# Row maxima of the next two attention jobs put ahead of the scaling of the current two, in a two-block transformer kernel

## The chip, the cores and the metric

The kernel runs on 1 core of one Trainium2 chip. The metric is the device time of one execution in microseconds (us). The kernel before takes 1802.4 us, the median of 3 runs that lie between 1797.99 and 1802.79 us. The profiled execution took 1802.4 us, and its span (from the first to the last recorded instruction) is 1800.6 us.

## The reference

Two transformer blocks of two layers each work on 256 tokens of width 1024, everything in float32. What matters here are the four attention stages between the matrix products. In all of them a head computes scores, a softmax over the keys and a weighted sum of values:

```python
def masked_softmax(s, mask):
    s = jnp.where(mask, s.astype(jnp.float32), NEG_INF)
    m = jnp.max(s, axis=-1, keepdims=True)
    p = jnp.where(mask, jnp.exp(s - m), 0.0)
    return p / jnp.maximum(jnp.sum(p, axis=-1, keepdims=True), TINY)
...
s = jnp.einsum('bqhd,bkhd->bhqk', qb, k, preferred_element_type=jnp.float32) * scale
p = masked_softmax(s, key_pos[None, :] <= q_pos[:, None])
return jnp.einsum('bhqk,bkhd->bqhd', p.astype(v.dtype), v)
```

- First block, layer 0 ("mla"): 8 causal heads of width 96, beside a gated linear attention.
- First block, layer 1 ("nsa"): 16 heads, each with two causal softmaxes over the 256 keys (selected blocks and window, which at this length both cover all earlier keys) and one over 15 compressed keys, mixed by three gates.
- Second block, both layers ("sec0", "sec1"): 16 heads, not causal: 6 grouped-query heads, 6 heads of a dilated window (a table of log-counts is added to the scores), 4 heads of a neighbourhood window with a bias. The three kinds are then normalised apart.

A feed-forward sublayer stands before and after the mixer in the first block, and behind it in the second. Those and the projections are plain matrix products with a gate.

## The kernel before, in words

Every engine has its own program, written out in order, and they meet only in semaphores. TensorE (PE) multiplies and transposes, VectorE (DVE) and ScalarE (ACT) read the products from PSUM banks, SyncE streams 255 weight units of 1 MB, and GpSimd (POOL) does small pieces. A float32 weight is split in two parts (`w_hi` by ACT, L1054; `w_lo` by DVE, L1356), and each product takes three matmuls. The feed-forward and projection phases are bound by those matmuls.

In an attention stage the unit of work is a job: one head (for nsa, one head of one branch) with all 256 queries, as two tiles of 128. Two jobs make a duo, numbered m. mla has 4 duos, nsa 16, sec0 and sec1 8 each, 36 in all. For each duo:

- PE `scores(m)` (L718; the causal mask is added by L725, the neighbourhood bias by L729) writes two of the four score banks. It waits until the exponentials of duo m-2 have read them.
- DVE `maxima` (L1511 for causal jobs, L1514 for the others, after L1508 adds the dilation table) writes the negative row maxima `negmax`.
- ACT `exponentials` (L1178) writes `prob` and the row sums.
- DVE `scale` (reciprocal L1531, products L1539, or L1536 with the gate for nsa) divides by the sums.
- PE `turn_p(m)` (L739) transposes `prob`; it waits for `p_scaled` of each of its two jobs.
- ACT `evac` (L1188) copies the transposed rows to `KT`.
- PE `values(m)` (L758 for the compressed part of nsa, L767, L769 or L772) multiplies them with the values.
- ACT copies a finished pair of heads (L1262, L1265, L1268), DVE makes its low part in mla and nsa (L1523), PE sums squares in sec (`square_sums`, L783), and DVE turns these into means (`kind_mean`, L1608 and L1610).

PE's order in a stage is the loop at L786 to L798: `scores(0)`, then for each m `scores(m + 1)`, `turn_p(m)`, `values(m - 1)`, and in sec from m = 3 `square_sums(m - 3)`. ACT's order is the loop at L1190: exponentials of duo m, evacuation of duo m-1, pair output of m-2. DVE's order is the loop at L1542 to L1553, the one that the change touches. In sec the duos 0 to 2 are the grouped-query heads, 3 to 5 the dilated ones, 6 and 7 those with the bias.

Of the kernel before, what the change touches and what calls it, by code (L numbers as in the profile page):

```python
# [189 lines left out]
def build(nc, stream, consts, gains, conv, x, positions, pos_rows, cmp_w1, cmp_w2, final_gain, gla_gain,  # L190
          gla_a2, gla_ba, q_gain2, k_gain2, rpb2, out):
    ctx = ExitStack()
    with ctx:
# [52 lines left out]
        def const(name):  # L246
            return cst[:, C[name][0]:C[name][1]]
# [114 lines left out]
        def pair_done(stage, m):  # L362

            n = JOBS_PER_PAIR[stage] // 2
            return m // n if m >= 0 and m % n == n - 1 else None

        def n_duos(stage):
            return len(heads[stage]) // 2
# [53 lines left out]
        def ncols(job, qt):  # L422
            return P if job["causal"] and qt == 0 else S
# [5 lines left out]
        def p_of(i, qt, lo, hi):  # L429
            return prob[:, i % 4 * 512 + qt * 256 + lo:i % 4 * 512 + qt * 256 + hi]  # L430
# [910 lines left out]
        def _(dve):  # L1341
            own = [0]

            def link(ins):

                own[0] += 1
                ins.then_inc(dve_own, 1)
                dve.wait_ge(dve_own, own[0])
# [150 lines left out]
            def attention(stage):  # L1499
                jobs, j0 = heads[stage], JOB0[stage]  # L1500

                def maxima(i):
                    if i >= len(jobs):
                        return
                    dve.wait_ge(s_done, j0 + i + 1)
                    b, job = bank[S_BANKS[i % 4]], jobs[i]
                    if "dil" in job:
                        link(dve.tensor_tensor(b[:, :], b[:, :], const("dil"), ALU.add))  # L1508
                    if job["causal"]:
                        for qt in range(NT):  # L1510
                            ins = dve.tensor_reduce(negmax[:, i % 4, qt:qt + 1], b[:, qt * S:qt * S + ncols(job, qt)],  # L1511
                                                    X_AXIS, ALU.max, negate=True)
                    else:
                        ins = dve.tensor_reduce(negmax[:, i % 4, :], b[:, :].rearrange("p (q s) -> p q s", q=2),  # L1514
                                                X_AXIS, ALU.max, negate=True)
                    ins.then_inc(nm_done, 1)

                def lo_part(pair):
                    if pair is None or stage[:3] == "sec":
                        return  # L1520
                    place = pair + (4 if stage == "mla" else 0)
                    dve.wait_ge(xth, 8 * TURN["m0" if stage == "mla" else "m1"] + place + 1)
                    dve.tensor_tensor(xt_lo[:, place, :], bank[4 + pair % 2][:, 0:S], xt_hi[:, place, :].bitcast(F32),  # L1523
                                      ALU.subtract).then_inc(xtl, 1)

                def scale(i):

                    if i >= len(jobs):
                        return
                    dve.wait_ge(exp_done, 2 * (j0 + i + 1))  # L1530
                    link(dve.reciprocal(rsum[:, i % 4, :], sums[:, i % 4, :]))  # L1531
                    for qt in range(NT):
                        v = p_of(i, qt, 0, ncols(jobs[i], qt))
                        if stage == "nsa":
                            c = 3 * jobs[i]["head"] + 1 + i // 2 % 2
                            ins = dve.tensor_scalar(v, v, rsum[:, i % 4, qt:qt + 1], gate[:, qt, c:c + 1], ALU.mult,  # L1536
                                                    ALU.mult)
                        else:
                            ins = dve.tensor_scalar(v, v, rsum[:, i % 4, qt:qt + 1], None, ALU.mult)  # L1539
                    ins.then_inc(p_scaled, 1)  # L1540

                maxima(0)  # L1542
                maxima(1)
                for m in range(n_duos(stage)):
                    scale(2 * m)
                    scale(2 * m + 1)
                    maxima(2 * m + 2)
                    maxima(2 * m + 3)
                    lo_part(pair_done(stage, m - 2))
                    if stage[:3] == "sec" and m == 6:  # L1550
                        kind_mean(int(stage[3]), 0)
                for m in (n_duos(stage) - 2, n_duos(stage) - 1):
                    lo_part(pair_done(stage, m))  # L1553
# [50 lines left out]
            def kind_mean(l, kind):  # L1604

                dve.wait_ge(o_sum, 8 * l + (3, 6, 8)[kind])
                dst = o_rs[:, kind * S:(kind + 1) * S]
                link(dve.tensor_scalar(dst, bank[5 if kind < 2 else 6][:, 0:S], 1.0 / (384, 384, 256)[kind], EPS,  # L1608
                                       ALU.mult, ALU.add))
                dve.reciprocal(dst, dst).then_inc(e_m, 1)  # L1610
# [172 lines left out]
            for k in range(4):  # L1783
                dve.wait_ge(xth, 8 * TURN["m0"] + 2 * (k // 2) + 2)
                dve.tensor_tensor(xt_lo[:, k, :], bank[4 + k // 2][:, (k % 2) * S:(k % 2 + 1) * S],
                                  xt_hi[:, k, :].bitcast(F32), ALU.subtract).then_inc(xtl, 1)
            feature_major("mla")
            attention("mla")
            mix_out(0)
            norm(2)  # L1790
# [3 lines left out]
            norm(4)  # L1794
            project(U["nsa_in"], NSA_BLOCKS, nsa_rotate, nsa_step)
            attention("nsa")
            mix_out(1)
            norm(5)
# [10 lines left out]
            for l in range(2):  # L1809
                norm(6 + 2 * l)  # L1810
                project(U[f"sec_in{l}"], SEC_BLOCKS, lambda c: sec_rms(l, c))
                feature_major(f"sec{l}")
                attention(f"sec{l}")

                kind_mean(l, 1)

                def scale(place):
                    g = G_OUT + 8 * l + out_tile(2, place)
                    kind = kind_of(place)
                    dve.wait_ge(e_mr, 2 * l + (1 if kind < 2 else 2))  # L1820
                    dve.scalar_tensor_tensor(o_t[:, place, :], o_t[:, place, :], gcol[:, g:g + 1],
                                             o_rs[:, kind * S:(kind + 1) * S], ALU.mult, ALU.mult).then_inc(o_scaled, 1)

                scale(0)
                for place in range(KD):
                    if place == 2:
                        kind_mean(l, 2)
                    if place + 1 < KD:
                        scale(place + 1)
                    dve.wait_ge(xth, 8 * TURN[f"m{2 + l}"] + place + 1)  # L1830
                    dve.tensor_tensor(xt_lo[:, place, :], o_t[:, place, :], xt_hi[:, place, :].bitcast(F32),
                                      ALU.subtract).then_inc(xtl, 1)
                mix_out(2 + l)
                norm(7 + 2 * l)
                ffn(4 + l)
# [174 lines left out]
```

## Time and profile before

| | |
|---|---|
| median of 3 runs | 1802.4 us |
| profiled execution | 1802.4 us, span 1800.6 us |
| PE matmuls, busy | 1683.3 us (93%) |
| PE weight loads, busy | 1526.4 us (85%) |
| DVE busy | 1024.3 us (57%) |
| ACT busy | 844.1 us (47%) |
| POOL busy | 152.2 us (8%) |
| mean granted clock of PE | 0.971 of full |

Busy times are averages over stages of different kinds. The attention stages are short: mla runs from about 303 to 321 us of the span, nsa from 826 to 885, sec0 from 1186 to 1232 and sec1 from 1530 to 1577. A timeline row gives the start in us, the busy time in us (of a merged row the time from the first start to the last end), the engine, the line, the operation, output<-inputs with shapes, the count, and in brackets the idle time of the engine before it with what ended it. "x8" for scores are 8 matmul passes of one duo, four of 128 and four of 256 columns in the causal stages. The end of a matmul is modelled, so the time between two starts is the better measure on PE.

### The profile page before, as it was taken

What the parts mean: (1) busy time and instruction counts of PE and PEld (TensorE: products, weight loads), DVE (VectorE), ACT (ScalarE), POOL (GpSimd) and SP (SyncE); (2) the same over time, 40 slices, a digit from 0 to 9 for tenths busy, and PEclk for the clock granted to TensorE, in tenths of its full rate; (3) what the DMA queues carried; (4) which work ended last, traced back from release to release, by engine and by line L of the source; (5) the groups of instructions that cost most, each with busy time, mean ns of one, the idle gap of its engine ahead of it and who ended that gap; (6) DMA issues with size and microseconds to landing.
All of it is one profiled execution on the core that took longest, in us unless ns stands there. A gap on an engine that the chain in (4) does not pass through costs nothing.

```text
span 1800.6 us, 28794 instructions
## 1 busy us (share of the span) xinstructions
PE 1683.3 (93%) x11689; PEld 1526.4 (85%) x11689; DVE 1024.3 (57%) x1303; ACT 844.1 (47%) x1185; POOL 152.2 (8%) x190
## 2 busy tenths in 40 slices
PE   7999997899999999998999998968999997899998
PEld 7999885799989999886689997946999987579997
DVE  6444555544455444668654445675655566666654
ACT  5344465444435443436544444564544454644443
POOL 0000011000000000230000002530000038000000
PEclk9999997999999999999999999989999998999999
DMA  7555441355545555432045555511545564025452
GB/s 267 187 186 187 162 153 61 133 194 186 186 164 188 185 181 181 154 118 71 25 176 187 183 179 139 201 48 47 187 166 197 182 180 163 1 100 190 177 188 92
DMA packets 40546, 276.85 MB, mean 154 GB/s; under 512 B 5505, under 2 KB 6290, under 8 KB 7570
## 3 DMA queue, kind: packets, MB, share of 16 engines
q1 hardware_dynamic: 39010, 271.00, 42.5%
q0 software_dynamic: 1456, 4.72, 1.7%
q8 instruction: 58, 0.95, 0.2%
q14 instruction: 22, 0.18, 0.0%
HBM read 274.65 MB, written 1.05 MB: 153 GB/s over the span
## 4 chain that ended last, share of the span: by engine, by line
PE 80%; DVE 9%; ACT 5%; POOL 3%; issue 2%; DMA 0%; SPq 0%; POOLq 0%; DVEq 0%; ACTq 0%
PE bank L661 19%; PE bank L642 14%; PE bank L644 14%; PE bank L643 14%; PE bank L622 5%; PE bank L573 3%; PE bank L574 3%; PE bank L575 3%; DVE w_lo L1356 2%; ACT prob L1178 1%; POOL proj L500 1%; ACT work L1064 1%; DVE prob L1536 1%; PE bank L718 1%; ACT w_hi L1054 1%
## 5 line engine op out<-in xcount | busy, mean ns | idle before, releaser
L1356 DVE TENSOR_TENSOR w_lo<-raw,w_hi 128x2048 fp32r<-128x2048 f32 x255 | 587.4, 2308 | 533.9 <-ACT w_hi L1054 533.2
L1054 ACT ACTIVATE w_hi<-raw 128x2048 fp32r<-128x2048 f32 x255 | 487.3, 1917 | 552.2 <-PE bank L644 404.0
L642 PE MATMUL bank<-xt_hi,w_hi 128*128 128x256 f32 x2112 | 599.8, 284 | 5.7 <-DVE xt_lo L1388 5.7
L644 PE MATMUL bank<-xt_hi,w_lo 128*128 128x256 f32 x2112 | 598.2, 283 | 0.0
L643 PE MATMUL bank<-xt_lo,w_hi 128*128 128x256 f32 x2112 | 598.1, 283 | 0.0
L642 PEld LDWEIGHTS bank<-xt_hi,w_hi 128*128 128x128 f32 x2112 | 405.6, 192 | 9.4 <-issue 5.0
L643 PEld LDWEIGHTS bank<-xt_lo,w_hi 128*128 128x128 f32 x2112 | 405.7, 192 | 2.5
L644 PEld LDWEIGHTS bank<-xt_hi,w_lo 128*128 128x128 f32 x2112 | 405.7, 192 | 0.0
L661 PE MATMUL bank<-w_hi,h_hi 128*128 128x512 f32 x528 | 208.3, 395 | 0.2
L661 PE MATMUL bank<-w_hi,h_lo 128*128 128x512 f32 x528 | 208.5, 395 | 0.0
L661 PE MATMUL bank<-w_lo,h_hi 128*128 128x512 f32 x528 | 208.2, 394 | 0.0
L573 PE MATMUL bank<-w_hi,xt_hi 128*128 128x256 f32 (+1 forms) x608 | 174.5, 287 | 2.3 <-DVE xt_lo L1388 2.3
L574 PE MATMUL bank<-w_lo,xt_hi 128*128 128x256 f32 (+1 forms) x608 | 172.9, 284 | 0.0
L575 PE MATMUL bank<-w_hi,xt_lo 128*128 128x256 f32 (+1 forms) x608 | 172.7, 284 | 0.0
L1848 POOL TENSOR_TENSOR rstd<-ms,neg_half 128x1 f32<-128x1 f32 (+2 forms) x24 | 14.8, 618 | 1322.1 <-DVE ms L1367 1270.0
L573 PEld LDWEIGHTS bank<-w_hi,xt_hi 128*128 128x128 f32 x608 | 117.7, 194 | 3.8 <-issue 3.8
L661 PEld LDWEIGHTS bank<-w_hi,h_lo 128*128 128x128 f32 x528 | 99.4, 188 | 23.1
L661 PEld LDWEIGHTS bank<-w_hi,h_hi 128*128 128x128 f32 x528 | 99.7, 189 | 21.5 <-issue 1.0
L574 PEld LDWEIGHTS bank<-w_lo,xt_hi 128*128 128x128 f32 x608 | 117.8, 194 | 0.0
L575 PEld LDWEIGHTS bank<-w_hi,xt_lo 128*128 128x128 f32 x608 | 117.6, 193 | 0.0
L661 PEld LDWEIGHTS bank<-w_lo,h_hi 128*128 128x128 f32 x528 | 99.5, 188 | 20.5
L1134 ACT ACTIVATE h_hi<-QT 128x512 fp32r<-128x512 f32 x66 | 41.7, 632 | 115.7 <-DVE QT L1467 115.7
(301 smaller groups left out, 1635.2 us busy)
## 6 DMA issues: line engine op xcount, KB each, us to landing
raw<-in_stream SPq DMA_DIRECT2D x255, 1024.0 KB, 4.9
work<-in_rpb POOLq DMA_DIRECT2D x32, 64.0 KB, 3.7
X<-in_x SPq DMA_DIRECT2D x2, 512.0 KB, 4.0
prob<-in_cmp_w POOLq DMA_DIRECT2D x1, 1024.0 KB, 5.3
O<-in_cmp_w POOLq DMA_DIRECT2D x1, 1024.0 KB, 7.0
out<-X SPq DMA_DIRECT2D x1, 1024.0 KB, 4.0
cst<-in_consts SPq DMA_DIRECT2D x1, 776.0 KB, 5.9
O<-in_final_gain POOLq DMA_DIRECT2D x1, 512.0 KB, 4.2
```

What stands on the lines that cost most here:

```text
L500: lnk(eng.tensor_tensor(head_view(c1, m1), head_view(c1, m1), g, ALU.mult))
L573: pe.matmul(dst, xt_hi[:, k, tok], w_hi[:, sl, cols], start=(k == 0), stop=False)
L574: pe.matmul(dst, xt_hi[:, k, tok], w_lo[:, sl, cols], start=False, stop=False)
L575: ins = pe.matmul(dst, xt_lo[:, k, tok], w_hi[:, sl, cols], start=False, stop=(k == KD - 1))
L622: ins = pe.matmul(bank[2 * t + half][:, :], lhs[:, k, tok], w[:, sl, cols], start=(k == 0 and lhs is xt_hi and w is w_hi), stop=(k == KD - ...
L642: pe.matmul(o, w_hi[:, sl, cols], xt_hi[:, k, :], start=(k == 0), stop=False)
L643: pe.matmul(o, w_hi[:, sl, cols], xt_lo[:, k, :], start=False, stop=False)
L644: ins = pe.matmul(o, w_lo[:, sl, cols], xt_hi[:, k, :], start=False, stop=(k == KD - 1))
L661: ins = pe.matmul(bank[4 + 2 * t + half][:, :], lhs[:, s % 2, tok], w[:, sl, cols], start=(s == 0 and j == 0 and lhs is h_hi and w is w_hi ...
L1054: act.activation(w_hi[:, sl, :], raw[:, sl, :], ACT.Copy).then_inc(hi_done, 1)
L1134: act.activation(h_hi[:, par, :], h_f, ACT.Copy).then_inc(hh_done, 1)
L1356: dve.tensor_tensor(w_lo[:, sl, :], raw[:, sl, :], w_hi[:, sl, :].bitcast(F32), ALU.subtract).then_inc(lo_done, 1)
```

## The change: maxima ahead of scale in the loop

In DVE's attention loop the two calls that take the maxima of duo m+1 stand now before the two calls that scale duo m, instead of behind them:

```diff
                 maxima(0)
                 maxima(1)
                 for m in range(n_duos(stage)):
+                    maxima(2 * m + 2)
+                    maxima(2 * m + 3)
                     scale(2 * m)
                     scale(2 * m + 1)
-                    maxima(2 * m + 2)
-                    maxima(2 * m + 3)
                     lo_part(pair_done(stage, m - 2))
                     if stage[:3] == "sec" and m == 6:
                         kind_mean(int(stage[3]), 0)
```

`maxima(i)` and `scale(i)` wait as before: the first for `s_done` of its job (set by PE at the end of its scores), the second for `exp_done` (set by ACT). Nothing else is changed, and the programs of PE, ACT, POOL and SyncE keep the order that they had.

DVE at the start of nsa, before; L1511 are the causal maxima (4 instructions a duo), L1531 and L1536 the scaling, one L1531 for each job:

```order
L1511 TENSOR_REDUCE negmax<-bank 128x1 x4
L1531 RECIPROCAL rsum<-sums 128x2
L1536 TENSOR_SCALAR prob<-prob,rsum,gate 128x128
L1536 TENSOR_SCALAR prob<-prob,rsum,gate 128x256
L1531 RECIPROCAL rsum<-sums 128x2
L1536 TENSOR_SCALAR prob<-prob,rsum,gate 128x128
L1536 TENSOR_SCALAR prob<-prob,rsum,gate 128x256
L1511 TENSOR_REDUCE negmax<-bank 128x1 x4
```

The same place after the change:

```order
L1511 TENSOR_REDUCE negmax<-bank 128x1 x8
L1531 RECIPROCAL rsum<-sums 128x2
L1536 TENSOR_SCALAR prob<-prob,rsum,gate 128x128
L1536 TENSOR_SCALAR prob<-prob,rsum,gate 128x256
L1531 RECIPROCAL rsum<-sums 128x2
L1536 TENSOR_SCALAR prob<-prob,rsum,gate 128x128
L1536 TENSOR_SCALAR prob<-prob,rsum,gate 128x256
L1511 TENSOR_REDUCE negmax<-bank 128x1 x4
```

The maxima of duos 0 and 1 now stand together at the start, and from there on the row of four maxima between two scalings is that of the duo after the next one: behind the scaling of duo 0 stood the maxima of duo 1, now those of duo 2.

PE in the middle of nsa, the same before and after; L718 and L725 are the scores of a duo, L739 the transposes of the duo before it, L758, L767 and L769 the values of the duo before that:

```order
L718 MATMUL bank<-QT 128x128 x2
L718 MATMUL bank<-QT 128x256 x2
L725 MATMUL bank<-causal_b,ident_b 128x2x128 x2
L739 MATMUL bank<-cst,prob 128x128 x6
L758 MATMUL bank<-work,KT 64x256 x2
L767 MATMUL bank<-KT,proj 64x256 x2
L769 MATMUL bank<-KT,proj 64x128 x2
L718 MATMUL bank<-QT 128x128 x2
```

The scores of a duo stand behind the transposes of the duo two before it, and nothing on PE has moved.

## Rows read from the trace of the kernel before

**Rows 1.** ScalarE's waits before L1178 over the whole span: releaser, us, times
```profile
  DVE negmax L1514: 19.7, 22
  DVE negmax L1511: 17.9, 20
```

**Rows 2.** Timeline of VectorE in nsa: two starts of maxima, scaling between them
```profile
846.29 1.15 DVE L1511 TENSOR_REDUCE negmax<-bank 128x1 f32<-128x128 f32 x4
...
847.89 0.17 DVE L1531 RECIPROCAL rsum<-sums 128x2 f32<-128x2 f32 x1 [0.45 <-ACT prob L1178]
...
849.48 1.15 DVE L1511 TENSOR_REDUCE negmax<-bank 128x1 f32<-128x128 f32 x4
```

**Rows 3.** Timeline of TensorE in nsa: values, then scores, of two duos
```profile
846.91 0.65 PE L767 MATMUL bank<-KT,proj 128*64 128x256 f32 x4
...
847.71 0.93 PE L718 MATMUL bank<-QT 64*128 64x128 f32 x8
...
850.10 0.65 PE L758 MATMUL bank<-work,KT 128*64 128x256 f32 x4
...
851.33 0.93 PE L718 MATMUL bank<-QT 64*128 64x128 f32 x8
```

**Rows 4.** Timeline in nsa: scores, and maxima that waited for them
```profile
838.74 0.93 PE L718 MATMUL bank<-QT 64*128 64x128 f32 x8
...
839.91 1.15 DVE L1511 TENSOR_REDUCE negmax<-bank 128x1 f32<-128x128 f32 x4 [1.41 <-PE bank L725]
```

**Rows 5.** Windows in nsa: us, busy (count) by engine, PEclk, DMA share, GB/s
```profile
841.00:881.00 40.00, 37.34 (x320) 22.87 (x314) 35.18 (x132) 33.14 (x135) 0.00 (x0) 1.00 0.01 1
```

**Rows 6.** Timeline of mla: maxima, next scores, next maxima
```profile
308.30 1.14 DVE L1511 TENSOR_REDUCE negmax<-bank 128x1 f32<-128x128 f32 x4
...
308.82 1.48 PE L718 MATMUL bank<-QT 96*128 96x128 f32 x8
...
311.36 1.15 DVE L1511 TENSOR_REDUCE negmax<-bank 128x1 f32<-128x128 f32 x4
```

**Rows 7.** Timeline of sec0: first scaling and the maxima behind it
```profile
1189.59 0.17 DVE L1531 RECIPROCAL rsum<-sums 128x2 f32<-128x2 f32 x1 [0.49 <-ACT prob L1178]
...
1191.23 1.28 DVE L1514 TENSOR_REDUCE negmax<-bank 128x2 f32<-128x512 f32 x2
```

**Rows 8.** Timeline of sec0, TensorE: values, square sums, scores of one duo
```profile
1203.54 0.65 PE L767 MATMUL bank<-KT,proj 128*64 128x256 f32 x4
...
1204.56 0.70 PE L783 MATMUL bank<-work,cst 128*128 128x256 f32 x2
...
1205.19 1.13 PE L718 MATMUL bank<-QT 64*128 64x256 f32 x8
```

**Rows 9.** Timeline of sec0, VectorE: from the dilated maxima to the scaling
```profile
1207.19 0.69 DVE L1508 TENSOR_TENSOR bank<-bank,cst 128x512 f32<-128x512 f32 x1
...
1209.86 0.15 DVE L1531 RECIPROCAL rsum<-sums 128x2 f32<-128x2 f32 x1
```

**Rows 10.** Timeline of sec0: scores with bias, last maxima, first mean
```profile
1215.26 1.14 PE L718 MATMUL bank<-QT 64*128 64x256 f32 x8
...
1217.49 0.69 DVE L1514 TENSOR_REDUCE negmax<-bank 128x2 f32<-128x512 f32 x1 [2.00 <-PE bank L729]
...
1218.96 0.41 DVE L1608 TENSOR_SCALAR work<-bank 128x256 f32<-128x256 f32 x1
```

**Rows 11.** Windows around the start of nsa, columns as in Rows 5
```profile
822.00:826.00 4.00, 1.64 (x17) 1.43 (x18) 3.93 (x6) 2.51 (x2) 0.00 (x0) 1.00 0.50 162
...
828.00:831.00 3.00, 0.07 (x1) 0.00 (x0) 2.51 (x8) 1.48 (x7) 0.00 (x0) 1.00 0.30 55
...
832.00:838.00 6.00, 5.80 (x27) 3.74 (x29) 4.95 (x20) 4.19 (x18) 0.00 (x0) 0.50 0.21 87
```

**Rows 12.** Timeline of TensorE in nsa at the low clock
```profile
833.03 1.65 PE L718 MATMUL bank<-QT 64*128 64x128 f32 x8
...
836.44 1.12 PE L758 MATMUL bank<-work,KT 128*64 128x256 f32 x4
```

## The prediction

> **What bounds the kernel now.** I read the page first: TensorE is busy for 93% of the span, but nearly all of that is feed-forward and projections, which the change doesn't touch. It touches only VectorE's order in the four attention stages, so I went to the waits on both sides of it. Over the span ScalarE's exponentials wait for the row maxima 42 times, 37.6 us in all [rows 1]. That is what an earlier maximum could remove.
>
> The timeline of nsa shows why. A turn of the loop (one duo) takes 3.19 us, from one start of maxima to the next [rows 2]. VectorE fills 2.74 of it (1.15 maxima, 1.59 scaling) and stands 0.45 idle until the first job's exponentials are done. So the bound is a ring of VectorE and ScalarE: maxima, exponentials of one job, scaling, next maxima. TensorE runs beside it. The maxima practically never wait for scores, since the scores of duo m+1 are multiplied while duo m is being scaled. That cover is what has to be watched.
>
> **What the change moves.** No instruction is added or removed. Per turn, 4 maxima (2 in sec, with 2 table additions in the dilated duos) move ahead of 6 scaling instructions. The stage has now this ring, from the order of the two programs:
>
> - TensorE issues the scores of duo m+2 behind the transposes of duo m (PE order: scores(m+1), transposes(m), values(m-1), scores(m+2)).
> - The transposes of duo m wait for the scaling of duo m.
> - The maxima of duo m+2 wait for the scores of m+2, and the scaling of m+1 now stands behind them on VectorE.
> - The transposes of m+1 wait for that scaling.
>
> Before, scaling of m+1 stood ahead of the maxima of m+2 and needed only exponentials, which ran while TensorE did scores. Now scaling m+1 can't start before scores m+2, and scores m+2 can't start before scaling m has ended. Transposes, values and scores on TensorE and maxima and scaling on VectorE come one after the other. ScalarE is not in the ring any more: the exponentials of m+1, released before duo m was scaled, are done by the time their scaling comes up, and so is the evacuation that the values wait for. The low part of a finished pair (L1523) falls into VectorE's new idle time and costs nothing.
>
> **A turn of nsa, at full clock.** Maxima 1.15 and scaling of both jobs 1.59 [rows 2]. From the point where the second job is scaled and VectorE is free to the point where TensorE is through with that job's transposes and issues the next group: 0.52 (308.30 to 308.82) [rows 6]. Values 0.80 (846.91 to 847.71) for one duo and 1.23 (850.10 to 851.33) for the next, which has the compressed part [rows 3]. Scores to the start of their maxima 1.17 (838.74 to 839.91), a case in which VectorE did wait for them [rows 4]. Together 4.43 + values, on average 5.4 us instead of 3.19.
>
> The maxima of duos 2 to 15 are in the ring, 14 turns. 14 x 4.43 = 62.0; the values of duos 0 to 12 stand in them, 7 x 1.23 + 6 x 0.80 = 13.4; the last duo's scaling follows directly, 1.6. That is 77.0, against 15 x 3.19 = 47.9 before. One turn of before had already waited 1.41 for scores [rows 4], so 49.3. At the start the maxima of duo 1 now delay the first scaling by 1.15, of which 0.45 falls in its idle time: +0.7. nsa: +28.4 us.
>
> **mla.** A turn is 3.06 (308.30 to 311.36) [rows 6]; without maxima 1.15 and idle 0.45 its scaling is 1.46. The scores are longer, 1.48 against 0.93 [rows 3, 6], so 1.72 to their maxima. Two turns of 1.15 + 1.46 + 0.52 + 1.72 = 4.85, once with values 0.8, then the last scaling 1.46: 12.0 against 3 x 3.06 = 9.2, and 0.7 at the start. mla: +3.5 us.
>
> **sec0 and sec1.** Scaling is 1.64 (1189.59 to 1191.23), plain maxima 1.28 [rows 7], dilated maxima with their additions 2.67 (1207.19 to 1209.86) [rows 9], the last two with bias 1.47 (1217.49 to 1218.96) [rows 10]. On TensorE: values 1.02, square sums 0.63, scores 1.13 [rows 8], with bias 2.23 to their first maxima [rows 10]; the hand-over is 0.6, eight transposes instead of six. The turns that lead to the scaling of duos 1 to 5 are:
>
> - plain, no values yet: 0.6 + 1.13 + 1.28 + 1.64 = 4.65
> - dilated: 0.6 + 1.02 + 1.13 + 2.67 + 1.64 = 7.06, twice, and 7.69 with square sums
> - bias: 0.6 + 1.02 + 0.63 + 2.23 + 1.47 + 1.64 = 7.59
>
> and 4.48 more to the start of duo 7's maxima, 38.5 in all. The first scaling is done about 1.2 late (1.28 of maxima put ahead, little idle time to take them), at 1192.4. So duo 7's maxima start at 1230.9 instead of 1217.49: +13.4. Behind them stand the scaling of duo 6, then the mean and the scaling of duo 7, where before only the latter two did: +1.6. Each sec stage: +15.0, both +30.
>
> **Sum at full clock.** 28.4 + 3.5 + 30 = 62 us. The profiled execution took 1802.4 us, as did the median, so 1864. I give these terms some 5 us either way.
>
> **The clock, bounded from both sides.** TensorE will stand still once a turn from the end of scores until the first job of the next duo is scaled: about 1.15 + 0.8 = 2.0 us in nsa, 2.2 in the plain and bias turns, 2.67 + 0.9 = 3.5 in the dilated ones. Rows of before show both answers. In 4 us with only 1.64 busy the granted clock stayed 1.00 (2.4 GHz); 3 us with 0.07 busy were followed by 6 us at 0.50 (1.2 GHz) although TensorE was then busy throughout [rows 11]. At the low level scores take 1.65 instead of 0.93 [rows 3, 12], values with the compressed part 2.30 (836.44 to 838.74) instead of 1.23 [rows 3, 4, 12]. With transposes in the same ratio (+0.4, an estimate) a turn of nsa costs 2.0 more, 28 over the stage. The sec stages by the same ratios cost 16 more each, mla 4. Lower end 0, upper end 64 us. Before, this would have been partly hidden; now all of it is in the ring. The dilated stops are longer than the one that cost the clock, those of nsa as long as the one that did not, but they come every turn. I take 40% of the upper end, 26 us. Forecast: 1864 + 26 = 1890.
>
> **A reading that speaks against it.** In nsa TensorE shows 37.34 busy us of 40 at full clock [rows 5]: it looks like the bound, so that an order on VectorE could neither win nor lose much. The weight loads fill only 22.87 of the 40. The Trainium skill ("Perfetto Trace Analysis", Identifying the Most-Contended Engine) says that matmul busy time misjudges a pipelined TensorE and that weight-load share is the measure; by that TensorE has room and the most a freed ring could gain is larger. The rival below is priced by both.
>
> **The rivals.**
>
> 1. *Full clock throughout.* For it: the 4 us with 1.64 busy. Against: the dilated stops of 3.5. 1864, some 5 either way. 22%.
> 2. *Low clock nearly throughout*, one fall in each turn and no time to return, since the low level held for 6 us. Against: at the low level the busy part of a turn is longer and the stops rarer. 1864 + 64 = 1928. 8%.
> 3. *The ring closes in part only*, for instance because TensorE is through with values earlier than the rows say, or because scores already lie in the banks in some stage. Half the price: about 1835. Against: one order of instructions in all four stages. 6%.
> 4. *Faster: ScalarE's wait is what counts.* Place: the exponentials. If the scores of m+2 were ready before scaling m+1 was due, VectorE would be the only bound, 2.74 a turn and 0.2 for the low part (0.4 every second duo), so up to 0.25 in each of some 30 turns: about -7, or -1 if TensorE as busy as it shows is the bound. It decides only if scores come without the transposes of the duo before, which PE's order excludes. 1795. 2%.
> 5. *No difference*, because the two groups of instructions only change places in VectorE's idle time. It has 0.45 a turn, and 1.15 move. 1802. 2%.
>
> **How the numbers follow.** The forecast of 1890 with a mixed clock (from 1872 to 1926) has 60%, rival 1 22%, 2 8%, 3 6%, 4 and 5 2% each. For 8 in 10 the range takes in most of rival 1 and the lower edge of rival 2: 1862 to 1926. Chances: faster by over 0.3% 2%, within 0.3% (about what this measurement can tell from none, 5 us) 2%, slower 96%.
>
> **What the changed profile would show.** VectorE's maxima waiting for TensorE (L718, L725, L729) in 28 turns, 1.5 to 3 us each (before: hardly any); ScalarE's waits grown as well, as it stands idle over half of each turn, but at no cost; TensorE waiting for the scaled `prob` at L739; turns of 5.2 and 5.7 in nsa by turns, and of 7.1 to 7.7 in the dilated duos, at full clock. Granted clock 0.50 in parts of nsa and most of the dilated duos. Wrong would be a turn of about 3.2 in nsa, scores that start before the scaling of the duo two before is done, or extra time outside the four stages.

## The result and the profile after

The changed kernel takes 1903.4 us (median of 4 runs, 1902.49 to 1905.59), the kernel before beside it 1801.0 us. The ratio is 1.0572, with a 95% interval of 1.0553 to 1.0592: slower by 102 us. The forecast was 1890, the range 1862 to 1926. The profiled execution after took 1908.3 us, a little more than those four; its span is 1906.5 us, 105.9 more than before.

Part 1 of the page of the profile after:

```profile
span 1906.5 us, 28794 instructions
## 1 busy us (share of the span) xinstructions
PE 1737.3 (91%) x11689; PEld 1551.9 (81%) x11689; DVE 1022.2 (54%) x1303; ACT 846.9 (44%) x1185; POOL 150.2 (8%) x190
```

The same instructions, and VectorE and ScalarE work as long as before. TensorE is busy for 54 us more with the same matmuls, which already says that part of them ran at the lower clock. The loss lies entirely in the four attention stages. From the first scores (L718) to the first product of the output projection (L622), read from the starts in both traces, in us:

| stage | before | after | growth | forecast, full clock |
|---|---|---|---|---|
| mla | 17.5 | 28.2 | 10.6 | 3.5 |
| nsa | 59.5 | 111.1 | 51.6 | 28.4 |
| sec0 | 46.5 | 68.5 | 21.9 | 15 |
| sec1 | 46.5 | 68.4 | 21.9 | 15 |
| sum | 170.1 | 276.2 | 106.1 | 62 |

What VectorE waited for, from the lines of the two kinds of maxima over the whole span after (releaser, us, times; first the causal ones, then those of sec, and last the table additions L1508 that stand ahead of the dilated ones):

```profile
  PE bank L725: 67.7, 18
...
  PE bank L729: 21.9, 8
  PE bank L718: 9.5, 6
...
  PE bank L718: 28.0, 6
```

These are the waits for scores, 127.1 us in 38; the same rows of the kernel before add up to 13.2 us in 10. There the maxima were what ScalarE waited for [rows 1]. The ring is seen in one turn of nsa, here VectorE and TensorE after (from the timeline; the rows between them are left out, those of ScalarE as well):

```profile
876.25 1.15 DVE L1511 TENSOR_REDUCE negmax<-bank 128x1 f32<-128x128 f32 x4 [3.97 <-PE bank L725]
...
877.32 0.15 DVE L1531 RECIPROCAL rsum<-sums 128x2 f32<-128x2 f32 x1
...
878.23 0.55 PE L739 MATMUL bank<-cst,prob 128*128 128x128 f32 x3 [1.91 <-DVE prob L1536]
...
879.01 0.90 PE L739 MATMUL bank<-cst,prob 128*128 128x128 f32 x3 [0.23 <-DVE prob L1536]
879.84 1.12 PE L758 MATMUL bank<-work,KT 128*64 128x256 f32 x4
...
882.17 1.01 PE L718 MATMUL bank<-QT 64*128 64x128 f32 x8
...
883.43 1.15 DVE L1511 TENSOR_REDUCE negmax<-bank 128x1 f32<-128x128 f32 x4 [4.15 <-PE bank L725]
```

Maxima, scaling, transposes, values, scores, and again maxima: 7.18 us from 876.25 to 883.43, where a turn took 3.19 [rows 2]. VectorE stands still for 4.15 of them, TensorE for 1.91 + 0.23. The values take 2.33 (879.84 to 882.17) and not 1.23 [rows 3]: they run at the low clock. Windows of the trace after around that turn, columns as in rows 5:

```profile
869.50:872.50 3.00, 0.86 (x6) 0.48 (x5) 2.63 (x10) 1.72 (x8) 0.00 (x0) 0.94 0.00 0
873.00:876.00 3.00, 3.00 (x19) 1.78 (x18) 0.00 (x0) 1.15 (x3) 0.00 (x0) 0.57 0.00 0
876.50:879.50 3.00, 1.04 (x6) 0.80 (x6) 2.71 (x11) 1.72 (x8) 0.00 (x0) 0.91 0.00 0
880.00:883.00 3.00, 3.00 (x20) 1.69 (x20) 0.00 (x0) 0.67 (x2) 0.00 (x0) 0.60 0.00 0
```

The first of the last three figures of a line is the granted clock. It alternates, and in the unkind order: at full level (0.94, 0.91) while TensorE mostly waits for VectorE, at the low one (0.57, 0.60) while it does its work without a pause. Over the whole of nsa the clock is low for 64.6 us, of which TensorE is busy for 58.7, and full for 46.5, of which it is busy for 19.8.

### The profile page after: what moved, and what is told of

Read it like the earlier page. It is cut to its first block, busy times and chain, and to the rows that moved or that the text cites. A ratio compares the mean times of both kernels' runs of the same rounds, so it can differ in the third digit from the quotient of the medians.

```text
span 1906.5 us, 28794 instructions
## 1 busy us (share of the span) xinstructions
PE 1737.3 (91%) x11689; PEld 1551.9 (81%) x11689; DVE 1022.2 (54%) x1303; ACT 846.9 (44%) x1185; POOL 150.2 (8%) x190
## 4 chain that ended last, share of the span: by engine, by line
PE 82%; DVE 10%; POOL 3%; ACT 3%; issue 1%; DMA 0%; SPq 0%; POOLq 0%; DVEq 0%; ACTq 0%
PE bank L661 18%; PE bank L642 13%; PE bank L643 13%; PE bank L644 13%; PE bank L622 4%; PE bank L573 3%; PE bank L575 3%; PE bank L574 3%; PE bank L718 3%; PE bank L739 2%; PE bank L767 2%; DVE w_lo L1356 1%; POOL proj L500 1%; DVE negmax L1511 1%; ACT work L1064 1%
## 5 line engine op out<-in xcount | busy, mean ns | idle before, releaser
L739 PE MATMUL bank<-cst,prob 128*128 128x128 f32 x248 | 54.9, 364 | 73.9 <-DVE prob L1539 40.9
L661 PEld LDWEIGHTS bank<-w_hi,h_hi 128*128 128x128 f32 x528 | 99.7, 189 | 21.5 <-issue 1.0
```

Of the source, the lines that this page charges most:

```text
L661: ins = pe.matmul(bank[4 + 2 * t + half][:, :], lhs[:, s % 2, tok], w[:, sl, cols], start=(s == 0 and j == 0 and lhs is h_hi and w is w_hi ...
L739: ins = pe.transpose(bank[T_BANKS[i % 2]][:, n * P:(n + 1) * P], p_of(i, qt, kt * P, (kt + 1) * P), ident)
```

## The experiments

My theory had two parts: a ring closed through TensorE's order (62 us), and the granted clock in that ring (the rest). The rivals were that early maxima cost by themselves, wherever they stand, and that the rest beyond 62 us is some other wait.

### The change in one stage alone

```diff
                 for m in range(n_duos(stage)):
-                    maxima(2 * m + 2)
-                    maxima(2 * m + 3)
+                    if stage == "nsa":
+                        maxima(2 * m + 2)
+                        maxima(2 * m + 3)
                     scale(2 * m)
                     scale(2 * m + 1)
+                    if stage != "nsa":
+                        maxima(2 * m + 2)
+                        maxima(2 * m + 3)
```

> The maxima stand ahead of the scaling in nsa only; mla, sec0 and sec1 have the old order. Theory (the ring scaling, transposes, values, scores, maxima closes in each stage by itself): about half of the loss stays. In the profiled execution of the changed kernel nsa grew by 51.6 us (59.5 to 111.1, first scores to first mixer product), so 1801 + 52 = 1853, within 5. Rival (a later stage pays for what an earlier one shifts, or the loss sits between the stages): nsa alone would give clearly more or less than its own 52 us.

Measured: 1853.1 us against 1797.7, ratio 1.0305 (1.0287 to 1.0322), so 55 us lost, within the 5 us that I gave around 52. The nsa stage takes 110.9 us, as in the changed kernel (111.1), and mla, sec0 and sec1 are back at 17.5, 46.5 and 46.5. Each stage pays for itself. Nothing is carried over.

### Untying the scores: two duos ahead on TensorE

```diff
                 scores(0)
+                scores(1)
                 for m in range(n_duos(stage)):
-                    scores(m + 1)
+                    scores(m + 2)
                     turn_p(m)
```

VectorE keeps the changed order.

> The changed kernel, and on TensorE the scores of duo m+2 are issued ahead of the transposes of duo m instead of behind them. Theory (ring through TensorE's order): the maxima of m+2 no longer depend on the scaling of m, VectorE fills its turn of 2.7 to 3.1 us, nsa turns are 3.0 to 3.2 us and the whole loss goes: 1785 to 1806 us. Rival A (maxima ahead of scaling cost by themselves on VectorE, or the loss is a bank or clock effect that needs no ring): 1880 or more. Rival B (scores ahead delay the transposes so that TensorE's order makes a ring of its own): 1815 to 1850.

Measured: 1786.3 us against 1797.7, ratio 0.9941 (0.9929 to 0.9954). The whole loss is gone, and the kernel is faster than the one before by 0.6%. With the same VectorE program, the only thing that decided between +102 and -11 us is whether scores m+2 stand behind or ahead of transposes m. That settles the ring, and refutes that early maxima cost by themselves. That early scores make a ring of their own (1815 to 1850) is out as well.

Timeline of nsa in this kernel (its lines are one further down than in the changed kernel: L1512 is L1511 there):

```profile
846.84 1.15 DVE L1512 TENSOR_REDUCE negmax<-bank 128x1 f32<-128x128 f32 x4
...
849.45 0.82 PE L739 MATMUL bank<-cst,prob 128*128 128x128 f32 x6
...
849.64 0.43 DVE L1524 TENSOR_TENSOR xt_lo<-bank,xt_hi 128x256 fp32r<-128x256 f32 x1
...
849.98 1.14 DVE L1512 TENSOR_REDUCE negmax<-bank 128x1 f32<-128x128 f32 x4
...
850.20 0.65 PE L758 MATMUL bank<-work,KT 128*64 128x256 f32 x4
...
851.43 0.93 PE L718 MATMUL bank<-QT 64*128 64x128 f32 x8
...
852.51 0.82 PE L739 MATMUL bank<-cst,prob 128*128 128x128 f32 x6
852.61 1.15 DVE L1512 TENSOR_REDUCE negmax<-bank 128x1 f32<-128x128 f32 x4
```

No row of either engine has a wait. Two turns take 5.77 us (846.84 to 852.61), 2.88 each, against 3.19 before; the one with the low part (L1524) takes 3.14, the one without 2.63. From 849.45 to 852.51 TensorE goes through transposes, values and scores back to back. VectorE's rows follow one another in the same way: from 838 to 868 us it is idle for 1.3 us in all, so both engines are full, and which of them sets the 2.88 is not shown. nsa takes 54.1 us.

### The same on the kernel before

The edit to TensorE is the one above, VectorE scales first.

> The kernel before, with only the scores two duos ahead on TensorE; VectorE scales first as before. Theory: the turn of 3.19 us in nsa is VectorE and ScalarE, scores were ready anyway, so nothing to gain, and the transposes come up to 1 us later behind the scores: 1798 to 1812 us. Rival (scores were what maxima waited for after all): faster by 5 us or more.

Measured: 1795.7 us against 1797.7, ratio 0.9988 (0.9979 to 0.9997). That is 2 us, just clear of nothing and below the lower end that I gave by 2. Of the 11 us of the previous kernel the early scores alone bring 2, and the early maxima the other 9, once they are allowed. The turn in nsa is still 3.18 us with ScalarE waiting for `negmax` in each. What the early scores take away are the few waits of VectorE for scores that the kernel before had: 13.2 us over the span there, 7.3 here.

```profile
848.54 1.14 DVE L1512 TENSOR_REDUCE negmax<-bank 128x1 f32<-128x128 f32 x4
...
849.19 0.37 ACT L1179 ACTIVATE prob<-bank,negmax 128x128 f32<-128x128 f32 x1 [0.50 <-DVE negmax L1512]
...
851.72 1.14 DVE L1512 TENSOR_REDUCE negmax<-bank 128x1 f32<-128x128 f32 x4
```

### The clock by itself: TensorE's stops filled

```diff
+                def filler(m):
+                    if not 1 <= m < n_duos(stage) - 1:
+                        return
+                    pe.wait_ge(pt_evac, j0 + 2 * m)
+                    for _ in range(28 if "dil" in jobs[2 * m + 2] else 14):
+                        pe.matmul(bank[T_BANKS[0]][:, 0:P], ident_b[:, :], ident_b[:, :], start=True, stop=True)
+
                 scores(0)
                 for m in range(n_duos(stage)):
                     scores(m + 1)
+                    filler(m)
                     turn_p(m)
```

> The changed kernel with 14 bfloat16 matmuls of 128 columns (28 in the turns before dilated maxima) that nobody reads, put on TensorE between the scores of m+1 and the transposes of m, where it stands still for 1.9 us and more anyway. Theory (ring at 62 us with TensorE at full clock, and the other 40 us from the granted clock): the clock stays at 1.00 through nsa, turns are 5.2 and 5.7 us by turns, 1801 + 62 = 1863, with 5 to 10 us more where the filling outlasts the stop. Rival (the extra 40 us are work or waits that do not hang on the clock, such as the evacuations): the same 1903 or more, as TensorE has more to do.

Measured: 1866.7 us against 1797.7, ratio 1.0382 (1.0367 to 1.0397). More work on TensorE, and yet 34 us less lost than in the changed kernel: 69 where it was 102, each kernel against the kernel before that ran beside it (1797.7 and 1801.0). The stages take 22.7, 89.6, 64.2 and 61.0 us, 237.5 together. That is 67 us more than before, where the sum at full clock said 62, and 39 less than in the changed kernel. Timeline of nsa (L1519 is the maxima's line, L791 the filling):

```profile
871.35 0.96 PE L791 MATMUL bank<-ident_b 128*128 128x128 bf16 x14
871.44 1.15 DVE L1519 TENSOR_REDUCE negmax<-bank 128x1 f32<-128x128 f32 x4 [2.51 <-PE bank L725]
...
873.43 0.55 PE L739 MATMUL bank<-cst,prob 128*128 128x128 f32 x3 [1.12 <-DVE prob L1544]
...
877.09 1.15 DVE L1519 TENSOR_REDUCE negmax<-bank 128x1 f32<-128x128 f32 x4 [2.61 <-PE bank L725]
...
882.31 1.15 DVE L1519 TENSOR_REDUCE negmax<-bank 128x1 f32<-128x128 f32 x4 [2.51 <-PE bank L725]
```

The filling ends before the transposes may start (871.35 + 0.96, against 873.43), so it is in nobody's way. Turns are 5.65 us (871.44 to 877.09) and 5.22 (to 882.31), as the terms of the prediction give them. The windows from 870 to 890 us, first of this kernel, then of the changed one:

```profile
870.00:890.00 20.00, 14.83 (x153) 9.73 (x150) 10.52 (x41) 10.57 (x41) 0.00 (x0) 1.00 0.01 2
```

```profile
870.00:890.00 20.00, 13.96 (x74) 7.92 (x74) 7.80 (x30) 8.32 (x32) 0.00 (x0) 0.72 0.00 1
```

The granted clock is 1.00 here and 0.72 there. In nsa it is 1.00 from 841 us to the end; over the whole stages it is 0.93, 0.94, 0.87 and 0.96, since the filling leaves out their first and last turns and does not hold it everywhere. So the two parts of the loss are at most 67 to 69 us of ring, some low clock still among them, and at least 34 to 39 us of clock.

### One member of the ring less: only the first job's maxima ahead

```diff
                     maxima(2 * m + 2)
-                    maxima(2 * m + 3)
                     scale(2 * m)
                     scale(2 * m + 1)
+                    maxima(2 * m + 3)
```

> In the changed order, only the maxima of the first job of duo m+1 stand ahead of the scaling of duo m, those of its second job behind it. Theory (every member of the ring is paid once a turn): the second job's maxima leave the ring, 0.58 us in 14 turns of nsa and 2 of mla, 0.64 in a plain, 1.33 in a dilated and about 0.8 in a bias turn of sec: 22 us less at an equal clock, 1881; up to 15 less again if TensorE's shorter stop lets the clock return more often, down to 1866. Rival (the loss comes from the mere order of the two groups, once a turn and whatever its size): halved, 1852, or unchanged, 1903.

Measured: 1867.9 us against 1798.0, ratio 1.0382 (1.0336 to 1.0427); its runs lie between 1860 and 1875, wider than any other. 70 us are lost instead of 102. Halving (1852) and no change (1903) are both outside. It is at the end of what I gave where the shorter stop also lets the clock return. How the gain divides between the 22 us of shorter ring and the clock this run doesn't tell for the whole; in mla it does. There the clock is 1.00 over the stage, where it was 0.61 in the changed kernel, and the stage takes 19.9 us instead of 28.2: 8.3 us less, of which the shorter ring is 1.2. Timeline of nsa:

```profile
871.68 0.62 DVE L1511 TENSOR_REDUCE negmax<-bank 128x1 f32<-128x128 f32 x2 [1.98 <-PE bank L725]
...
873.13 0.55 PE L739 MATMUL bank<-cst,prob 128*128 128x128 f32 x3 [1.39 <-DVE prob L1536]
...
873.77 0.62 DVE L1511 TENSOR_REDUCE negmax<-bank 128x1 f32<-128x128 f32 x2
```

TensorE's stop is 1.39 instead of 1.91, since the second group of maxima (873.77) comes when the transposes run already.

### Two members less: values and square sums behind the scores

```diff
                 scores(0)
+                scores(1)
                 for m in range(n_duos(stage)):
-                    scores(m + 1)
                     turn_p(m)
+                    scores(m + 2)
                     values(m - 1)
```

> The changed kernel, and on TensorE the scores of duo m+2 come directly behind the transposes of duo m, ahead of the values of m-1 instead of behind them; the tie of scores to transposes stays. Theory: values (0.80 and 1.23 us in nsa, 1.02 in sec) and square sums (0.63) leave the ring and fill TensorE's stop instead. A turn of nsa is 4.4 us in both kinds of duo, 28 us less over all stages at full clock, and the clock stays up since TensorE's stop shrinks to about 1 us: 1801 + 62 - 28 = 1835, within 6. Rival (the ring is only scores, maxima and scaling of neighbouring duos and values were never in it): 1900 or more.

Measured: 1845.2 us against 1798.0, ratio 1.0273 (1.0244 to 1.0303), 10 above the forecast and outside the 6 that I gave. The loss is 47 us instead of 102. Timeline of nsa:

```profile
864.07 1.15 DVE L1512 TENSOR_REDUCE negmax<-bank 128x1 f32<-128x128 f32 x4 [1.71 <-PE bank L725]
864.07 0.65 PE L767 MATMUL bank<-KT,proj 128*64 128x256 f32 x4
...
868.49 1.15 DVE L1512 TENSOR_REDUCE negmax<-bank 128x1 f32<-128x128 f32 x4 [1.38 <-PE bank L725]
868.49 0.65 PE L758 MATMUL bank<-work,KT 128*64 128x256 f32 x4
```

The turn is 4.42 us with the shorter values and with the longer ones alike, which is the 4.43 of the prediction without its values. They run beside the maxima now. What I had wrong is the clock: it does not stay up throughout. In nsa it is low at the start, where it was low in the kernel before as well [rows 11], and full from 842 us on:

```profile
831.90:842.10 10.20, 7.56 (x34) 4.15 (x34) 4.24 (x18) 4.47 (x20) 0.00 (x0) 0.50 0.21 87
842.10:903.80 61.70, 45.43 (x366) 26.40 (x365) 38.15 (x143) 35.95 (x141) 0.00 (x0) 1.00 0.00 1
```

The two turns in the low stretch take 5.61 us each, and the stage 77.4, where 59.5 + 28.4 - 13.4 = 74.5 would be the sum at full clock. The other three stages have a mean clock of 0.85, 0.85 and 0.87 and hold the rest of what is above the forecast.

## Why the prediction was right, and where it was off

**The bound before** was read rightly: VectorE and ScalarE in turn, with TensorE close behind. Freed of both rings, nsa goes to 2.88 us a turn, with TensorE and VectorE both full. The rival that saw a gain gave a floor of 2.74 plus 0.2 of low part for VectorE, which is near it, and took the busy TensorE of [rows 5] for a possible bound: -1 to -7. With scores untied it is -11, which are two edits and not this one.

**The ring** is as predicted, with all its members. Tied to transposes: the loss; untied: none. Values in it: 5.65 and 5.22 us a turn; values out: 4.42.

**Its price at full clock**, 62 us, came to 67 with the stops filled, and part of those 5 is clock that the filling did not hold. By stage the filled kernel lost 5.2, 30.1, 17.6 and 14.5 us where 3.5, 28.4, 15 and 15 stood. In sec1, where the clock was best held (0.96), a plain turn takes 4.55 us, the dilated ones 7.03 and 7.66, and duo 7's maxima start 13.1 us later than before, where 4.65, 7.06, 7.69 and 13.4 stood; in sec0 the clock was 0.87. One piece I had not seen is the end of a stage, where TensorE has values left when the last scaling is done. In mla after, the last scaling ends at 323.65, and:

```profile
325.17 1.51 PE L739 MATMUL bank<-cst,prob 128*128 128x128 f32 x6 [0.72 <-ACT KT L1188]
```

The wait for `KT` is not new (in the kernel before it was 1.37 us, at 317.44); what is new is that these transposes start 1.5 us after the last scaling has ended instead of beside it. From the end of the last scaling to the first product of the output projection mla takes 3.4 us before, 4.1 with the stops filled and 7.1 in the changed kernel, nsa 3.7, 4.5 and 7.0. So the piece is under 1 us a stage with the stops filled, and the rest of it goes with the low clock. This is read from the traces and was not tried by itself.

**The clock** is the step that was mis-sized. I took 40% of an upper end of 64 us, 26, and no row stands behind that share. The stages of the profiled executions have 106 - 62 = 44, and filling the stops gives 34 to 39 back, some 60% of the upper end. By stage it gives back 5.5 in mla, 21.5 in nsa, 4.3 in sec0 and 7.4 in sec1, where the upper ends were 4, 28, 16 and 16: more than the whole in mla, three quarters in nsa, less than half in sec.

The reason I gave was wrong too. I compared the length of a single stop (2.0 us in nsa) with two stops of before, one of some 2.4 us that did not cost the clock and one of 3 us that did [rows 11]. But the first of them did cost it in the trace after. In the changed kernel TensorE has the same work and the same stop of 2.36 us ahead of nsa's first scores, the same 1.64 us busy in 4, and there the clock falls; the scores take 1.66 us:

```profile
834.70:838.70 4.00, 1.64 (x15) 1.43 (x15) 3.93 (x6) 2.51 (x2) 0.00 (x0) 0.91 0.48 156
...
838.33 1.66 PE L718 MATMUL bank<-QT 64*128 64x128 f32 x8 [2.36 <-DVE QT L1487]
```

In the kernel before the row was:

```profile
825.59 0.93 PE L718 MATMUL bank<-QT 64*128 64x128 f32 x8 [2.36 <-DVE QT L1487]
```

So the row that spoke for a kept clock told what happened once, and that the result still lies in the range is in part luck. In the changed kernel the clock falls with stops of 1.91 us, one in every turn, with another 0.23 between the two jobs: in 876.50 to 879.50 TensorE is busy for 1.04 of 3 us, and the low clock follows. It often rises again sooner than after the 6 us that I read before. It goes up and down with the turn for long stretches, and the low level falls mostly on the busy part, where it costs, the full one largely on the stop, where it brings little. A share of time at the low level therefore understates its price.

**The signs to look for**: VectorE's waits for scores, TensorE's waits for `prob` and ScalarE's grown waits were there, and maxima that wait for scores in turn after turn. The turns of 5.2 and 5.7 us came only with the clock held up; in the changed kernel they are 6.4 to 7.3 in nsa and 8.7 to 10.3 in the dilated duos. The waits for scores were larger than the 1.5 to 3 us that I gave: 67.7 us in 18 in the causal stages, 3.8 each. The low clock covered about half of the dilated duos and not most of them, and 22 of the 28 us of mla, which these signs did not name.

## What to carry to other kernels

Before an instruction is moved ahead on an engine that works in order, follow what it waits for all the way back. If that chain passes through the instruction it now stands in front of, even one iteration earlier and by way of another engine, a cover has been traded for a ring. Filling an idle 0.45 us cost 2.2 us a turn here. The repair is not to take the move back but to run the producer one step further ahead as well: both together are faster (1786 us) than either alone (1903 and 1796) and than the original.

And a ring that leaves TensorE waiting once a turn should be priced stage by stage, with its own part at the low clock as the upper end. In nsa, with a turn of 5 to 7 us, 21.5 of 28 us came true; in sec, with longer turns, less than half.

## What the runs showed of the hardware

- With a stop of 1.9 us in each turn of some 7 us the clock went to 0.50 again and again. The granted clock of nsa stood at 0.72 from 870 to 890 us, and filling the stops gave 34 to 39 us back over the four stages. 14 small bfloat16 matmuls in the stop (0.96 us) held it at 1.00 from 841 us to the end of nsa, with turns as long as the terms at full clock.
- The same work with the same stop of 2.36 us was followed by the full clock in one execution and by the low one in another, so one row is no proof that a stop is harmless.
- The clock didn't need a long stretch of work to return: from 848 to 886 us and from 896 to 940 it went up and down about once per turn. Before, after one long stop, it had stayed low for over 6 us [rows 11], and in the changed kernel too it stayed low for some 10 us at a time, at the start of nsa and from 886 to 896.
- In the kernel with scores two ahead, neither TensorE's nor VectorE's rows in nsa have a gap that counts, and two turns take 5.77 us. The exponentials of 128x256 take 0.49 to 0.51 us there and 0.46 to 0.48 in the kernel with early scores alone. Why is not shown.
